# Attention scores on one Trainium2 core: the small rotary term as two products of 64 rows instead of two of 128

### What is the reference?

```python
s = (jnp.einsum('bqhd,bkhd->bhqk', qn_b, k_nope)
     + jnp.einsum('bqhr,bkr->bhqk', qr_b, k_rope)).astype(jnp.float32) * scale
p = jax.nn.softmax(s, axis=-1).astype(v.dtype)
return jnp.einsum('bhqk,bkhd->bqhd', p, v)
```

### Which lines change?

The product with `krT_lo` for the latent keys is done by 64 rows only: the first half of the keys by the 64 rows of `qr` that hold the queries' high part, the second half by the other 64 rows, for which ScalarE writes a second copy of the high part into a new buffer, `qr_other`. Both stand at the end of the tile, next to each other. The low·low part is no longer computed there. The context tile of a head's first score tile keeps its form and is moved ahead of the latent ones.

```diff
+    qr_other = [Map(nc, at).new(f"qr_other{b}", [P, N_TOK], F32R) for b, at in enumerate((M.x_raw_at, M.qk_at + 4 * (2 * KG * N_TOK + 2 * N_KEY)))]
...
             def evac_qr(n):
                 act.wait_ge(rot_sum, 2 * (n // 2) + 2)
                 act.activation(qr[n % 2][own(n), :], rot[n // 2 % 2][own(n), :], ACT.Copy).then_inc(e_hi, 1)
+                if n == 0:
+                    act.wait_ge(*M.front_stored[-1])
+                act.activation(qr_other[n % 2][own(n + 1), :], rot[n // 2 % 2][own(n), :], ACT.Copy).then_inc(r_other, 1)
...
-                def one(out, rows, k0, k1):
+                if u == 0:
+                    pe.wait_ge(r_other, a + 1)
+
+                def wide_part(out, rows, k0, k1):
                     product(pe, out, qn[b][0][:, rows], qn[b][1][:, rows], kn[b][0][:, k0:k1], kn[b][1][:, k0:k1], True, False)
                     pe.matmul(out, qr[b][:, rows], M.krT_hi[:, k0:k1], start=False, stop=False)
-                    return pe.matmul(out, qr[b][:, rows], M.krT_lo[:, k0:k1], start=False, stop=True)
 
                 rows = bass.ts(u + 1, P)
                 out = lat_scores(u)
+                if u == 0:
+                    wide_part(ctx_scores(), slice(0, P), 0, N_CTX)
+                    pe.matmul(ctx_scores(), qr[b][:, 0:P], M.krT_lo[:, 0:N_CTX], start=False, stop=True)
                 for h in range(2):
-                    ins = one(out[:, h, :], rows, N_CTX + h * HALF, N_CTX + (h + 1) * HALF)
-                if u == 0:
-                    ins = one(ctx_scores(), slice(0, P), 0, N_CTX)
+                    wide_part(out[:, h, :], rows, N_CTX + h * HALF, N_CTX + (h + 1) * HALF)
+                for h, q in ((0, qr), (1, qr_other)):
+                    part = own(a + h)
+                    ins = pe.matmul(out[:, h, :], q[b][part, rows], M.krT_lo[part, N_CTX + h * HALF:N_CTX + (h + 1) * HALF],
+                                    start=False, stop=True)
                 ins.then_inc(s_done, 1)
```

More of the change, by code:

```diff
@@ L942, in phase_heads @@
     assert m.at <= M.x_raw_at <= M.qk_at
+    qr_other = [Map(nc, at).new(f"qr_other{b}", [P, N_TOK], F32R) for b, at in enumerate((M.x_raw_at, M.qk_at + 4 * (2 * KG * N_TOK + 2 * N_KEY)))]
+    assert M.x_raw_at + 4 * N_TOK <= M.qk_at
     LT = N_LAT // P
@@ L955, in phase_heads @@
         o_out, tab_in = [M.pool_sem("o_out0"), M.pool_sem("o_out1")], sem("tab_in")
-        first_x_hi, first_w_hi = sem("first_x_hi"), sem("first_w_hi")
+        first_x_hi, first_w_hi, r_other = sem("first_x_hi"), sem("first_w_hi"), sem("r_other")
         M.o_out = o_out
```

### What does the profiler show before the change?

How to read it: one execution, slowest core, us unless ns; L and a number is a source line. 1 busy time by engine, 2 the same in 40 slices (tenths; PEclk the granted TensorE clock), 3 DMA queues, 4 the chain that set the end, 5 groups by cost and what they waited for, 6 DMA issues and landing times. The chain is left out here.

```text
span 3371.4 us, 39986 instructions
## 1 busy us (share of the span) xinstructions
PE 3266.1 (97%) x16068; PEld 2532.5 (75%) x16068; DVE 2126.3 (63%) x1876; ACT 1389.1 (41%) x1275; POOL 359.0 (11%) x444
## 2 busy tenths in 40 slices
PE   6999999999999999989999999959999999999997
PEld 4788888888887999988888888746666666666664
DVE  3355564565551777763233243269999999899997
ACT  3221122221211444442121222237777777777775
POOL 0020010110001000000111112110111111111102
PEclk9999999999999999999999999979999999999999
DMA  9575554485543010125353445359999999999999
GB/s 382 216 238 173 199 182 165 162 276 190 197 178 113 34 44 35 38 88 216 119 175 137 152 167 180 132 177 379 383 383 396 397 383 389 390 395 388 386 390 336
DMA packets 144975, 788.84 MB, mean 234 GB/s; under 512 B 20016, under 2 KB 31312, under 8 KB 64992
## 3 DMA queue, kind: packets, MB, share of 16 engines
q1 hardware_dynamic: 102160, 667.32, 51.4%
q0 software_dynamic: 42688, 119.68, 11.8%
HBM read 719.03 MB, written 67.90 MB: 233 GB/s over the span
## 5 line engine op out<-in xcount | busy, mean ns | idle before, releaser
L102 DVE TENSOR_TENSOR w_lo<-w_stage,w_hi 128x2048 fp32r<-128x2048 f32 x379 | 863.4, 2287 | 95.2 <-ACT w_hi L97 94.4
L97 ACT ACTIVATE w_hi<-w_stage 128x2048 fp32r<-128x2048 f32 x379 | 727.3, 1920 | 299.4 <-PE e_ps L109 299.4
L107 PE MATMUL i_ps<-w_hi,hT_hi 128*128 128x512 f32 (+1 forms) x1440 | 563.5, 391 | 1.5 <-DVE hT_lo L594 0.9
L109 PE MATMUL i_ps<-w_hi,hT_lo 128*128 128x512 f32 (+1 forms) x1440 | 555.0, 385 | 0.0
L108 PE MATMUL i_ps<-w_lo,hT_hi 128*128 128x512 f32 (+1 forms) x1440 | 554.7, 385 | 0.0
L107 PE MATMUL e_ps<-w_hi,xgT_hi 128*80 128x512 f32 x1024 | 403.9, 394 | 0.0
L108 PE MATMUL e_ps<-w_lo,xgT_hi 128*80 128x512 f32 x1024 | 402.9, 393 | 0.0
L109 PE MATMUL e_ps<-w_hi,xgT_lo 128*80 128x512 f32 x1024 | 400.4, 391 | 0.0
L107 PE MATMUL p_ps<-w_hi,xT_hi 128*128 128x512 f32 x960 | 377.9, 394 | 1.8 <-DVEq L1692 1.8
L599 DVE TENSOR_TENSOR w_lo<-w_raw,w_hi 128x2048 fp32r<-128x2048 f32 (+1 forms) x72 | 161.7, 2246 | 338.3 <-ACT w_hi L464 338.1
L109 PE MATMUL p_ps<-w_hi,xT_lo 128*128 128x512 f32 x960 | 374.0, 390 | 0.0
(11 more groups left out here) (337 smaller groups left out, 4474.8 us busy)
## 6 DMA issues: line engine op xcount, KB each, us to landing
w_stage<-in_w_e SPq DMA_DIRECT2D x384, 1024.0 KB, 7.2
w_stage<-in_w_ada SPq DMA_DIRECT2D x96, 1024.0 KB, 6.8
w_raw<-in_w_in SPq DMA_DIRECT2D x64, 1024.0 KB, 4.9
w_stage<-in_w_o_gm SPq DMA_DIRECT2D x16, 1024.0 KB, 6.7
w_stage<-in_w_o_mla SPq DMA_DIRECT2D x16, 1024.0 KB, 5.3
w_stage<-in_w_out SPq DMA_DIRECT2D x16, 1024.0 KB, 5.0
acts<-evacuated POOLq DMA_DIRECT2D x60, 256.0 KB, 4.7
side<-acts POOLq DMA_DIRECT2D x40, 256.0 KB, 5.5
```

The source lines that it names most:

```text
L97: act.activation(dst, src, ACT.Copy).then_inc(st.hi, 1)
L102: dve.tensor_tensor(dst, src, hi.bitcast(F32), ALU.subtract).then_inc(st.split, 1)
L107: pe.matmul(out, x_hi, w_hi, start=first, stop=False)
L109: return pe.matmul(out, x_lo, w_hi, start=False, stop=last)
```

### What were the times without the change?

| | |
|---|---|
| time, median of 3 | 3373.51 us (3371.66 to 3374.61) |
| profiled execution: time, span | 3373.57 us, 3371.4 us |
| TensorE (PE) busy over the span | 3266.1 us, 97% |
| VectorE (DVE), ScalarE (ACT) busy over the span | 2126.3 us, 1389.1 us |
| mean of a score product of 384 columns with `krT_lo` (with those of 128) | 330 ns, 144 of them |

### What was predicted before the run?

TensorE was taken to bound the heads stage. Switches at 0.26 to 0.34 us against 0.17 saved lose 0.09 to 0.17 per tile, 6 to 11 us; taking about 7 gave 3380.5 us, range 3364 to 3390.

### What happened to the run time?

The kernel needs nearly the same time, 0.37% more.

The kernel became slower: 3385.77 us (median of 7 runs, 3384.38 to 3387.71) against 3373.44 us (7 runs, 3371.66 to 3375.3), 12.3 us more. The ratio of the times is 1.0037, with a 95% interval of 1.0027 to 1.0047. The profiled execution took 3385.44 us and its span is 3383.4 us.

What follows compares the result with a forecast made beforehand.

Steps and rivals of the forecast that it cites:

- TensorE as what sets the time of the heads stage: Heads stage: TensorE busy 370 of 375 us, ScalarE 178, so TensorE's savings or additions go straight to the end.
- The extra copy on ScalarE at nothing: Heads stage, one copy per head: at most 16 of ScalarE's 197 us free, so counted as nothing.
- The saving of at most one product's distance: Per score tile, two krT_lo products side by side save at most 0.17 us, 11 us over 64 tiles.
- The price of the switches: Entering and leaving 64-row form in each score tile: two switches at 0.09 us plus weights loaded in the open.
- halves that don't overlap: Score tile's krT_lo pair: if the two halves did not overlap either, the time would be near 3390 us.
- the forecast's own estimate of 0.26 to 0.34 us: Per score tile: 0.18 us for two switches plus 0.08 to 0.16 for weights loaded in the open.
- The low end: Of 6 to 11 us net loss over the score tiles, the low part was taken, about 7 us.
- the switch it was read from, to the router's products of 16 columns: At the router, the first 16-column product starts 0.32 us after the last wide one, not 0.23: 0.09 lost.
- The 0.08 us for weights not loaded ahead: Behind the router's group, a wide product without weights loaded ahead holds up the next, 0.31 us instead of 0.23.
- The strongest way to the other side: Score tiles: row switch drains nothing, weights load ahead, 11 us kept, 3362.5 us; faster by over 0.2% had chance 0.22.

### Why was the forecast right in its direction and too small in its size?

The main cause: in each of the 64 score tiles TensorE goes from products of 128 rows to products of 64 rows and back, and this costs 0.35 to 0.39 us, twice what the overlap of the two products saves. With the copies, the waits and the new order kept and only the 128-row form put back, the kernel took 3375.66 us; with the 64-row pair it took 3385.77, and 3373.44 before the change. So 10.1 of the 12.3 us come from the form of the pair.

- TensorE as what sets the time of the heads stage: right. In the profiled executions that stage grew by 13.5 us and the whole span by 12.0, with TensorE busy 372 of 375 us in the middle of the stage.
- The extra copy on ScalarE at nothing: right to within what the runs resolve. With the copy and without the 64-row form the heads stage took 433.15 us, against 432.40 before. The time of that kernel was 2.6 us over the kernel before, with an interval of 0 to 6 us; what of that is real, and from which part, stays open.
- The saving of at most one product's distance, 0.17 us per tile, 11 us: right. With both 64-row products on the same rows, where they can't overlap, the kernel took 12.4 us more, 0.19 us per tile. The records show the pair starting 0.01 us apart in the rounded view, 3 or 4 ns in each of the 64 tiles. The Trainium skill, "TensorE: Matmul & The Clock Gate", Part 3: Packing small matmuls — row/col tiling, says that matmuls on different row groups run concurrently, starting some 4 ns apart; the trace agrees.
- The price of the switches, taken as 0.28 us per tile (the 7 us forecast as loss and the 11 us counted as saved, over 64 tiles): the term that was mis-sized. It measured 0.35 to 0.39 us. The kernel with both 64-row products on the same rows, which makes the switches without any overlap, took 3398.15 us, 0.35 us per tile over the one with products of 128 rows in their place; the heads stages of the two, 458.28 and 433.15 us, give 0.39. The forecast's own figure for halves that don't overlap, 3390, was too small by the same term. In the change itself the heads stage, 445.89 us, lies 0.20 us per tile over those 433.15, on top of the 0.17 that the overlap had saved.
- Where the price lies, by the distances between starts in one tile: 0.10 us before the pair, since neither its weight loads nor its matmuls start until 0.27 us behind the last wide product (0.17 is usual); 0.11 us for the pair's weights, loaded only as it starts; about 0.08 us more until the transposes start; and 0.05 us for the transposes' own weights. The sum is 0.34 us. The medians over all 64 tiles bear it out, against the kernel with products of 128 rows in the same place: 0.27 us from the last product with `krT_hi` to the pair instead of 0.17, 0.37 from the pair to the transposes instead of 0.35, and 0.17 from the first transpose to the next matmul instead of 0.11. That is 0.18 us lost per tile after the saving, 11 us in all.
- The step that failed was the choice within the forecast's own estimate of 0.26 to 0.34 us. The low end was taken because the switch it was read from, to the router's products of 16 columns, is one of columns and this one of rows. A switch of rows costs no less: 0.10 us was lost ahead of the pair, where 0.09 had been read at the router, and the weight loads stood idle 0.25 us there, 64 times of 64. And weights load in the open at both ends of the stretch, not at one. By the upper end the forecast would have been 11 us, near the 12.3 measured.
- One of the two parts of that estimate was misread, and its size came out near by luck. The 0.08 us for weights not loaded ahead was taken from the first wide product behind the router's group, which holds the next up for 0.31 us instead of 0.23. But four transposes on the whole array stand between, and the trace of the kernel before shows the same 0.31 us behind four such transposes with no product of the router ahead of them:

```profile
2053.05 0.60 PE L1775 MATMUL p_ps<-ident,xg_first 128*128 128x128 f32 x4
2053.41 0.48 PE L107 MATMUL p_ps<-w_hi,xT_hi 128*128 128x512 f32 x1
2053.72 0.39 PE L108 MATMUL p_ps<-w_lo,xT_hi 128*128 128x512 f32 x1
...
2061.63 0.66 PE L1775 MATMUL p_ps<-ident,xg_first 128*128 128x128 f32 x4
2062.05 0.48 PE L107 MATMUL p_ps<-w_hi,xT_hi 128*128 128x512 f32 x1
```

  So that 0.08 us is no part of a switch. What the way back from the router's products cost the first work behind it is in the transposes: 0.42 us from their start to the next product, instead of 0.36. Those 0.06 us are what transposes lose behind the pair, too.
- The strongest way to the other side, a switch that drains nothing, 3362.5 us: ruled out. With the two products put apart, so that twice as many switches are made for the same work, the kernel took 3426.35 us, 40.6 us more than the change. The Trainium skill, "TensorEngine Tiling (Array Packing)", section Tiling Modes, says that changing the tiling mode drains TensorE; the trace agrees, with 0.27 us from the last wide product to the pair where 0.17 is usual.
- That the pair was the trouble by itself, two streams disturbing each other, is ruled out too. With the pair issued twice in a row the kernel took 12.7 us more than with one pair and its heads stage 11.4, 0.18 to 0.20 us per tile, about the distance of one wide product.

### What carries over to other kernels?

Two products of 64 rows on different rows of the array cost what one of 128 rows does, but only once TensorE is in that form; going in and out costs here as much as two products of 384 columns. So count the switches, not the products: one pair per switch loses 0.16 us by the times and 0.20 by the stage. With 0.17 to 0.19 us saved by each pair, a second pair behind the same switch would about break even, and a third would be needed for a clear gain (an estimate from these runs, not tried). In the trace, measure a matmul by the distance to the next start, and look at whether the weight loads ahead of it waited for nothing but the issue.

### What did the runs show of the hardware that was not expected?

The switch costs twice at each end: the first matmul on the other side starts later (0.10 us going in, about 0.08 coming out), and its weights are loaded only as it starts, which holds up the matmul behind it. The second part differed with what came behind: 0.11 us where a product of 384 columns in float32r followed, 0.05 to 0.06 where fp32 transposes did. The weights of the two row halves load side by side (0.18 us each, both starting at 1302.99), and within a run of pairs they are loaded ahead as usual (with the pair issued twice, 0.10 us behind the first pair's, at 1296.75 for a pair that starts at 1296.92).
